# Up-projection: the value half as split matmuls, its low weights subtracted by GpSimd

### Which function is being tuned?

```python
def conv_ffn(h, w_up_l, w_dwc_l, w_down_l, on_grid):
    p = h @ w_up_l
    val, gate = p[..., :D_FF], p[..., D_FF:]
    rows = length // GRID_W
    gate = lax.conv_general_dilated(
        gate.reshape(bsz, rows, GRID_W, D_FF), w_dwc_l[:, :, None, :],
        window_strides=(1, 1), padding='SAME',
        dimension_numbers=('NHWC', 'HWIO', 'NHWC'),
        feature_group_count=D_FF).reshape(bsz, length, D_FF)
    return (jax.nn.silu(gate) * val) @ w_down_l
```

### Which lines change?

The value half goes through the same split form as the gate half. ScalarE now rounds all 2048 columns of a chunk to `w_hi` where it rounded the gate's 1024. The low part of the value's 1024 columns is subtracted by GpSimd, for the chunks from the third on; the low part of the gate's half stays with VectorE, and the first two chunks were already prepared whole. TensorE waits for both. The first chunk is multiplied block by block as the modulated activations come. GpSimd's last ada loads are issued between its subtractions, two after every fourth chunk.

```diff
--- before.py
+++ after.py
@@ -448,10 +448,23 @@
         @block.gpsimd
         def _(pool):
             pool.wait_ge(S(f"ada_first{ADA_FIRST - 1}"), 16)
-            for m in range(ADA_N):
+            def ada_load(m):
                 if m >= 2:
                     pool.wait_ge(S("ada_used"), m - 1)
                 pool.dma_start(ada_raw[:, m % 2, :], io["ada"][m + ADA_FIRST]).then_inc(S(f"ada_loaded{m % 2}"), 16)
+
+            for m in range(46):
+                ada_load(m)
+            for c in range(2, FB):
+                n = N_UP + c
+                pool.wait_ge(S("hi_ready"), n + 1)
+                nc.gpsimd.tensor_tensor(w_lo[:, n % 2, 0:CH // 2], raw[:, n % RAW, 0:CH // 2],
+                                        w_hi[:, n % 2, 0:CH // 2].bitcast(f32), ALU.subtract).then_inc(S("value_lo"), 1)
+                if c >= 5 and c % 4 == 1:
+                    ada_load(46 + (c - 5) // 2)
+                    ada_load(47 + (c - 5) // 2)
+            for m in range(46 + (FB - 5 + 3) // 4 * 2, ADA_N):
+                ada_load(m)
 
 
 
@@ -575,19 +588,16 @@
                                    act_hi[s][:, k, :], act_lo[s][:, k, :], k + b == 0, k == KT - 1, shared=True)
                 return last
 
-            def up_chunk(wp, slot, bank, m=None):
-
-                for k in range(KT):
-                    if m is not None:
-                        pe.wait_ge(S("mod_pre"), 16 + k + 1)
-                    mm(ps[:, bank, 0:T], raw[:, slot, k * P:(k + 1) * P], h_up[:, k, :], start=k == 0, stop=k == KT - 1)
-                for k in range(KT):
-                    if m is not None:
-                        pe.wait_ge(S("mod_lo"), 8 * m + k + 1)
-                    o = (KT + k) * P
-                    last = mm3(ps[:, bank, T:2 * T], w_hi[:, wp, o:o + P], w_lo[:, wp, o:o + P],
-                               act_hi[1][:, k, :], act_lo[1][:, k, :], k == 0, k == KT - 1)
-                return last
+            def up_chunk(wp, bank, m=None):
+
+                if m is None:
+                    for b in range(2):
+                        for k in range(KT):
+                            o = (b * KT + k) * P
+                            last = mm3(ps[:, bank, b * T:(b + 1) * T], w_hi[:, wp, o:o + P], w_lo[:, wp, o:o + P],
+                                       act_hi[1][:, k, :], act_lo[1][:, k, :], k == 0, k == KT - 1)
+                    return last
+                return mod_chunk(wp, bank, 1, m)
 
             def tok_half(wp, bank, t, hf, s):
 
@@ -1027,7 +1037,9 @@
                     pe.wait_ge(S("lo_ready"), i + (N_UP + c + 1))
                     pe.wait_ge(S("evicted"), J_UP if first else i + (J_UP + c - 3))
                     more = {"m": 2} if first and c == 0 else {}
-                    up_chunk((N_UP + c) % 2, (N_UP + c) % RAW, c % 4, **more).then_inc(S("chunk_done"), 1)
+                    if i + c >= 2:
+                        pe.wait_ge(S("value_lo"), i + c - 1)
+                    up_chunk((N_UP + c) % 2, c % 4, **more).then_inc(S("chunk_done"), 1)
             for first in range(0, FB, 4):
                 up(first, min(4, FB - first))
                 if first + 4 <= FB:
@@ -1588,9 +1600,9 @@
                 act_(gacc[:, c, :], ps[:, c % 4, T:2 * T], ACT.Copy, scale=vec[:, bass.ds(e + (V1["dwc"] + 4 * FB), 1)])\
                     .then_inc(S("gate_in"), 1)
                 if isinstance(i, int):
-                    prep(i + n + 2, (i + n + 2) % RAW, (i + n) % 2, CH // 2 if i + c + 2 < FB else 0)
+                    prep(i + n + 2, (i + n + 2) % RAW, (i + n) % 2)
                 else:
-                    prep((i + (n + 2), i * (16 // RAW) + loaded(n + 2)), (n + 2) % RAW, n % 2, CH // 2)
+                    prep((i + (n + 2), i * (16 // RAW) + loaded(n + 2)), (n + 2) % RAW, n % 2)
                 if not (first and c == 0):
                     up_tanh(i, c)
                 if not (first and c < 2):
```

### Where does the old version spend its time?

One profiled execution on the slowest core, in us unless ns is written; L12 is line 12 of the kernel. 1 busy time (PEld: TensorE's weight loads), 2 busy tenths in 40 slices (PEclk: granted clock), 3 DMA queues, 4 the chain that ended last, 5 costly groups with the idle time before them and its releaser, 6 DMA issues. The chain is left out here.

```text
span 1733.2 us, 31572 instructions
## 1 busy us (share of the span) xinstructions
PE 1666.8 (96%) x13762; PEld 1517.9 (88%) x13762; DVE 1074.0 (62%) x1388; ACT 817.5 (47%) x1105; POOL 34.3 (2%) x68
## 2 busy tenths in 40 slices
PE   5998899999999999999999999999999999999998
PEld 4896788798877889999998889889989999989897
DVE  4466664588864555468775655566447778666464
ACT  3245414533333535446745644454444585455353
POOL 0000000000000000000000000000000000000000
PEclk8999999999999999999999999999999999999999
DMA  9776533556578544444555455545344445535552
GB/s 392 278 266 245 196 148 147 195 203 258 198 252 302 179 150 170 136 146 181 173 193 174 157 188 190 191 146 194 125 144 170 171 165 178 191 138 181 194 194 97
DMA packets 70674, 329.18 MB, mean 190 GB/s; under 512 B 5904, under 2 KB 7952, under 8 KB 40080
## 3 DMA queue, kind: packets, MB, share of 16 engines
q1 hardware_dynamic: 61184, 258.63, 42.8%
q0 software_dynamic: 9216, 67.11, 10.0%
q10 hardware_dynamic: 144, 1.51, 0.2%
HBM read 326.18 MB, written 1.05 MB: 189 GB/s over the span
## 5 line engine op out<-in xcount | busy, mean ns | idle before, releaser
L1871 DVE TENSOR_TENSOR w_lo<-raw,w_hi 128x2048 fp32r<-128x2048 f32 x207 | 474.5, 2292 | 469.7 <-ACT w_hi L1251 469.3
L464 PE MATMUL ps<-act_hi,w_hi 128*128 128x256 f32 x2480 | 700.6, 283 | 13.3 <-DVE act_lo L1939 5.2
L465 PE MATMUL ps<-act_lo,w_hi 128*128 128x256 f32 x2480 | 691.8, 279 | 0.0
L466 PE MATMUL ps<-act_hi,w_lo 128*128 128x256 f32 x2480 | 691.6, 279 | 0.0
L1251 ACT ACTIVATE w_hi<-raw 128x2048 fp32r<-128x2048 f32 (+1 forms) x224 | 412.1, 1840 | 555.0 <-PE ps L466 545.5
L464 PEld LDWEIGHTS ps<-act_hi,w_hi 128*128 128x128 f32 x2480 | 468.3, 189 | 20.8 <-issue 15.3
L465 PEld LDWEIGHTS ps<-act_lo,w_hi 128*128 128x128 f32 x2480 | 468.6, 189 | 0.8
L466 PEld LDWEIGHTS ps<-act_hi,w_lo 128*128 128x128 f32 x2480 | 467.9, 189 | 0.0
L464 PE MATMUL ps<-w_hi,mlp_hi 128*128 128x512 f32 x256 | 100.6, 393 | 0.5 <-DVE w_lo L1879 0.3
L466 PE MATMUL ps<-w_hi,mlp_lo 128*128 128x512 f32 x256 | 100.7, 393 | 0.0
L465 PE MATMUL ps<-w_lo,mlp_hi 128*128 128x512 f32 x256 | 100.0, 391 | 0.0
(11 more groups left out here) (428 smaller groups left out, 1893.2 us busy)
## 6 DMA issues: line engine op xcount, KB each, us to landing
raw<-stream SPq DMA_DIRECT2D x210, 1024.0 KB, 4.8
ada_raw<-ada POOLq DMA_DIRECT2D x64, 1024.0 KB, 7.5
raw<-stream SPq DMA_DIRECT2D x24, 512.0 KB, 5.1
raw<-stream SPq DMA_DIRECT2D x36, 256.0 KB, 3.9
ada_f<-ada SPq DMA_DIRECT2D x4, 1024.0 KB, 14.2
ada_a<-ada SPq DMA_DIRECT2D x3, 1024.0 KB, 19.5
raw<-stream SPq DMA_DIRECT2D x16, 128.0 KB, 3.8
consts_stage<-consts_a SPq DMA_DIRECT2D x1, 1728.0 KB, 32.9
```

The source lines that it names most:

```text
L464: mm(out, ah, bh, start=first, stop=False, skip_group_check=shared)
L465: mm(out, ah, bl, start=False, stop=False, skip_group_check=shared)
L466: return mm(out, al, bh, start=False, stop=last, skip_group_check=shared)
L1871: tt(w_lo[:, s2, :], raw[:, s4, :], w_hi[:, s2, :].bitcast(f32), ALU.subtract).then_inc(S("lo_ready"), 1)
```

### What were the times without the change?

| | |
|---|---|
| median of 3 runs | 1737.53 us (1733.07 to 1738.04) |
| the profiled execution | 1735.04 us, span 1733.2 us |
| mean granted TensorE clock | 0.994 of full speed |
| PE (TensorE matmul) busy | 1666.8 us, 96% |
| PEld (TensorE weight load) busy | 1517.9 us, 88% |
| DVE (VectorE) busy | 1074.0 us, 62% |
| ACT (ScalarE) busy | 817.5 us, 47% |
| POOL (GpSimd) busy | 34.3 us, 2% |
| the up-projection's chunks | about 341 to 490 us of the span |

### What was expected?

VectorE was to become the limit, locked out by GpSimd's reads: 5.94 + 2.0 = 7.95 us a chunk, a loss of 1.2 us for each of 20 chunks. 1737.5 + 24 = 1761 us, range 1730 to 1776 us.

### What happened to the run time?

Change in run time: +1.3%.

The kernel with the change took 1759.04 us (median of 4 runs, 1755.05 to 1764.78) against 1737.78 us before (4 runs on the same chip). The ratio is 1.0134, with a 95% interval of 1.0111 to 1.0157: 21 us slower. The forecast was 1761 us.

The account below looks back on a forecast made before the run.

Parts of the forecast that it names:

- TensorE's gain: Up-projection: replacing the value half's plain fp32 matmuls saves 0.75 us of TensorE work in each of 22 chunks, 16 us.
- VectorE without slack: Up-projection: four chunks take VectorE 23.8 us against TensorE's 24.0 after the change, so anything lengthening its 5.94 us lengthens the stage.
- GpSimd and VectorE can't read together: Likeliest case, up-projection: GpSimd's subtraction blocks VectorE's two-SBUF-input instructions, a loss of 1.2 us for each of 20 chunks, 24 us.
- the bounds of 1.36 and 2.7 us: GpSimd's subtraction of 1024 columns: 1.36 us at VectorE's rate, 2.7 us at half that rate.
- The sum of 7.95 us a chunk: VectorE's time per up-projection chunk if reads exclude each other: 5.94 us of its own plus 2.0 for GpSimd's subtraction.
- The strongest other way: Up-projection: engines overlap freely, TensorE keeps the pace, 16 us less some 2 us of start-up, 1723 us; faster had chance 0.22.

### Why was the prediction right?

The main cause: each of GpSimd's 20 subtractions (2.57 us on average) holds up one VectorE instruction with two SBUF inputs until GpSimd is done, so that this instruction takes 2.3 to 2.7 us where it took 0.42 or 0.48, and VectorE then sets the pace of the stage at 7.89 us a chunk, where TensorE had set it at 6.77. That is 1.12 us for each of 20 chunks, 22 us; the kernel went from 1737.8 to 1759.0 us. The stage's length, from the start of writing `h_up` to the copy of the last gate, in each kernel:

| kernel | stage, us | whole kernel, us |
|---|---|---|
| before | 149.6 | 1737.8, and 1735.3 beside the experiments |
| the change | 171.4 | 1759.0 |
| the change without GpSimd's subtraction | 134.7 | 1723.0 |
| the subtraction made by VectorE | 149.2 | 1736.4 |
| GpSimd subtracts other tiles, TensorE doesn't wait | 172.1 | 1759.8 |
| GpSimd only writes zeros, TensorE doesn't wait | 134.7 | 1722.7 |

Point by point:

- **TensorE's gain, said to be 0.75 us a chunk.** It exists. With the subtraction left out a chunk takes 6.06 us (362.85 to 484.12 for 20), 0.71 us under 6.77, and the stage is 14.9 us shorter. Split matmuls are quicker than the plain fp32 ones here even with ScalarE rounding twice as much.
- **VectorE without slack, said to need 5.94 us a chunk.** Also right, with 5.85 us measured. With GpSimd's subtraction left out VectorE still doesn't hold TensorE up: four chunks and an ada block take 24.0 to 24.5 us, and TensorE is busy through all 28 us of a window in that stage.
- **GpSimd and VectorE can't read together, said to cost 2.0 us a chunk.** Right in kind. With the same subtraction on tiles that nobody uses, and no wait for it, the kernel took 1759.8 us and the held instructions stayed. With GpSimd only writing, it took 1722.7 us. A held `mid_lo` loses 2.2 us (2.59 against 0.42), between the bounds of 1.36 and 2.7 us. Over all 20 subtractions the loss is 2.07 us each: 176 taps grew from 481 to 617 ns, 23.9 us, and eight `mid_lo` by 2.19 us, 17.5 us. The sum of 7.95 us a chunk compares with 7.89. That the middle of two rough bounds on a duration that no row showed came within 0.1 us of this is luck; that VectorE would pay about GpSimd's duration is not.
- **The Trainium skill, "SBUF — State Buffer", "Who interferes with whom",** states that a VectorE instruction with two SBUF inputs contends with a GpSimd one that reads SBUF and not with one that only writes, and that the ports they share are an exclusive lock. Both parts agree with these traces: 2.59 us for an instruction of 0.42 us that started after a subtraction, and 2.89 us for a subtraction that started after a VectorE instruction, but 0.48 and 0.69 us as ever beside the fill.
- **The Trainium skill, "GPSIMD Engine Reference", section 3.1,** gives 4497 ns for 2048 columns, an estimate of 2.25 us for 1024. The profile shows 2.57 us on average with the wait for VectorE's running instruction in it, and 2.2 to 2.3 us from the end of that instruction on: the estimate agrees with the second.
- **The strongest other way, free overlap at 1723 us.** It didn't come, but its number is what the kernel takes once nothing excludes VectorE: 1723.0 us with GpSimd's subtraction left out and 1722.7 us with GpSimd only writing. Against the 1735.3 us measured beside them that is a gain of 12 to 13 us, where 14 had been forecast.

What the forecast left out is TensorE's clock. Where TensorE had waited 2.33 us for the low weights, before 411.09, its clock fell to half. These are 2 us windows of the changed kernel (stretch, length, then busy us and instructions of PE, PEld, DVE, ACT and POOL, then the granted clock, DMA share, GB/s):

```profile
408.00:410.00 2.00, 0.77 (x7) 0.57 (x6) 1.86 (x6) 1.55 (x5) 0.00 (x0) 1.00 0.86 340
410.00:412.00 2.00, 0.91 (x4) 0.91 (x5) 1.85 (x6) 1.60 (x1) 0.31 (x1) 0.77 1.03 426
412.00:414.00 2.00, 2.00 (x11) 2.00 (x11) 2.00 (x2) 0.00 (x0) 2.00 (x1) 0.50 1.00 422
414.00:416.00 2.00, 2.00 (x17) 2.00 (x16) 2.00 (x6) 0.00 (x0) 0.29 (x1) 0.88 0.78 328
```

At 0.50 (the 1.2 GHz level) TensorE did 11 matmuls in 2 us, and some 20 in the windows at full clock. The chunk's matmuls took some 1.6 us longer than at full clock (7.16 us from the first start to the last, against some 5.6). The wait and the slow clock together made this chunk late, and the next gate copy came 9.48 us behind the last. But VectorE, still at work on the chunk before, hardly noticed: from one group of three taps to the next it took 8.06 and 8.01 us up to there, and 8.17 us across the late copy. In the whole kernel it stands still for 6.1 us in all ahead of its 176 taps, against 23.8 us before the change. The clock fell this way six times in the changed kernel's stage, and at no time in that stage of the kernel before, where TensorE didn't wait. So the slow clock comes with the waiting here; what it adds was not measured by itself.

Subtracting all on VectorE brought nothing either (1736.4 us against 1735.3): its 0.97 us a chunk took back the whole gain of the split matmuls. The change takes work from TensorE and puts reading from SBUF on VectorE or GpSimd, and in this stage neither could do it without holding VectorE up.

### What carries over to other kernels?

Before work goes to an idle GpSimd, count VectorE's busy time in that stage, not over the kernel: VectorE stood at 62% over all and at 84% here. If GpSimd's instruction reads SBUF and VectorE's have two SBUF inputs, add the durations of both engines, as if they were one. That is an upper bound: here it gives 5.85 + 2.57 = 8.42 us a chunk, and 7.89 were measured, since GpSimd's duration holds its own wait for VectorE and an instruction with one SBUF input can pass. To find such a lock, look for single instructions that end just behind another engine's, and test it with the same work on tiles that nobody uses.

### What I had not expected of the hardware

- GpSimd's fill of 2048 columns took 1.81 us and cost VectorE nothing; its subtraction of 1024 columns took 2.57 us on average and cost VectorE 2.2 us where it held a `mid_lo`.
- The exclusion goes both ways. A GpSimd subtraction that started while a VectorE piece still had 0.63 us to run took 2.89 us, and one that found 0.12 us left took 2.39 us.
- A VectorE instruction with one input in SBUF and one in PSUM kept its 0.42 us in the middle of a GpSimd subtraction.
- A VectorE subtraction of 512 columns between two dependent taps costs some 0.4 us net of what it fills, where it costs 0.60 us elsewhere: two added pieces, one of each kind, cost 0.97 us together instead of 1.20.
- After 2.33 us of idle TensorE the granted clock was 0.50 for some 3 us (0.77, 0.50 and 0.88 in three windows of 2 us).
